# A hybrid MLA and linear-attention layer on eight cores: products on 64, 17 and 1 rows padded to 128 rows, and two rotary products joined into one

## The edit

Products that used fewer than 128 rows or 128 weight columns are brought to full tiles: the upper half of the rotary tiles (`kgT` in attention, `q_ropeT`, `q_m`, `krT_r`) is set to zero, the gate product takes all of `kgT` against a `WGA` that is zero outside rows 64 to 80, the one-row product with `onef` takes all rows of a column that is zero below the first, the linear attention computes the whole 128x128 score tile of a head at once, and the query's rotary and rotated columns stand side by side in `w_uq`, so that one product of 128 columns replaces two of 64; DVE then multiplies once and adds the two halves. Each tile is zeroed once: `WGA`, `kgT` and `q_m` by DVE, `q_ropeT` and `krT_r` by POOL.

```diff
@@ pa_pool
+            e.wait_ge(s_init, 3)
             e.dma_start(out=WGA[64:81, :], in_=w_ga).then_inc(s_wkg, 16)
@@ pa_pe, keys_gates
-                    e.matmul(PS[6][0:T, 400 + j:401 + j], lhsT=rb_r[G % 2][0:1, j * 128:j * 128 + T], rhs=onef[0:1, 0:1],
+                    e.matmul(PS[6][0:T, 400 + j:401 + j], lhsT=rb_r[G % 2][:, j * 128:j * 128 + T], rhs=onef[:, 0:1],
@@ g_pe, gate and attn
-                e.matmul(PS[3][0:T, :], lhsT=kgT[64:81, s * 128:s * 128 + T], rhs=WGA[64:81, :], start=True, stop=True,
+                e.matmul(PS[3][0:T, :], lhsT=kgT[:, s * 128:s * 128 + T], rhs=WGA, start=True, stop=True,
...
-                    e.matmul(PS[5][:, c + 64:c + 128], lhsT=kT, rhs=qT[:, 64:128], start=h == 0, stop=True, skip_group_check=True)
-                    i = e.matmul(PS[5][0:64, c:c + 64], lhsT=kT[:, 0:64], rhs=qT[:, 0:64], start=False, stop=True,
+                    i = e.matmul(PS[5][:, h * 128:(h + 1) * 128], lhsT=kT, rhs=qT, start=h == 0, stop=True,
@@ q_pool
             e.dma_start(out=WUQ, in_=w_uq_t.rearrange("p (k n) -> p k n", k=4)).then_inc(s_wuq, 16)
+            e.wait_ge(s_p, p_at[("r", 23)] + 1)
+            e.memset(q_ropeT[64:128], 0.0).then_inc(s_init, 1)
@@ q_pe
-                px, pxr = PS[4 + n % 2 * 2][0:64, 0:N], PS[5 + n % 2 * 2][0:64, 0:N]
                 for c in range(4):
-                    e.matmul(px, lhsT=WUQ[:, c, h * 192 + 128:h * 192 + 192], rhs=c_qnT[:, c, t0:t0 + N], start=c == 0,
-                             stop=c == 3, skip_group_check=True)
-                for c in range(4):
-                    i = e.matmul(pxr, lhsT=WUQ[:, c, 1536 + h * 64:1600 + h * 64], rhs=c_qnT[:, c, t0:t0 + N], start=c == 0,
-                                 stop=c == 3, skip_group_check=True)
+                    i = e.matmul(PS[4 + n % 2 * 2][:, 0:N], lhsT=WUQ[:, c, h * 256 + 128:h * 256 + 256], rhs=c_qnT[:, c, t0:t0 + N],
+                                 start=c == 0, stop=c == 3, skip_group_check=True)
@@ q_dve
-                dve_step(e.tensor_tensor(out=ta[0:64, 0:N], in0=px, in1=ROPQ[0:64, 0, t0:t0 + N], op=ALU.mult))
-                k = dve_step(e.tensor_tensor(out=tb[0:64, 0:N], in0=pxr, in1=ROPQ[0:64, 1, t0:t0 + N], op=ALU.mult))
+                k = dve_step(e.tensor_tensor(out=ta[:, 0:N], in0=PS[4 + n % 2 * 2][:, 0:N], in1=ROPQ[:, t0:t0 + N], op=ALU.mult))
                 e.wait_ge(d_self, k)
-                e.tensor_tensor(out=q_ropeT[0:64, h, t0:t0 + N], in0=ta[0:64, 0:N], in1=tb[0:64, 0:N],
+                e.tensor_tensor(out=q_ropeT[0:64, h, t0:t0 + N], in0=ta[0:64, 0:N], in1=ta[64:128, 0:N],
@@ c_pool
                     e.wait_ge(s_qlat, 4)
+                    for i in range(3):
+                        e.memset(krT_r[i][64:128, :], 0.0).then_inc(s_init, 1)
@@ c_pe
-                e.matmul(PS[v % 3][:, lo:512], lhsT=kgT[0:64, ks], rhs=q_ropeT[0:64, h, q_cols(a, s)], start=False,
+                e.matmul(PS[v % 3][:, lo:512], lhsT=kgT[:, ks], rhs=q_ropeT[:, h, q_cols(a, s)], start=False,
...
-                        e.matmul(PS[v % 3], lhsT=q_m[0:64, q, :], rhs=krT_r[c % 3][0:64, :], start=False, stop=True,
+                        e.matmul(PS[v % 3], lhsT=q_m[:, q, :], rhs=krT_r[c % 3], start=False, stop=True,
...
-            e.wait_ge(s_qm, 3)
+            e.wait_ge(s_qm, 5)
+            e.wait_ge(s_init, 8)
@@ c_dve
+            e.memset(q_m[64:128], 0.0).then_inc(s_qm, 1)
+            e.memset(kgT[64:128, :], 0.0).then_inc(s_qm, 1)
             e.wait_ge(s_qlat, 5)
             e.tensor_copy(out=ckvn[0:64, :], in_=PSB[2][0:64, 0:512]).then_inc(s_qm, 1)
```

More of the change, by code:

```diff
@@ L104, in build_consts @@
     c, s = rope_tables(own)
-    ropeq = np.zeros((128, 2 * NOWN), np.float32)
-    ropeq[0:64, 0:NOWN] = np.concatenate([c, c], axis=1).T
-    ropeq[0:64, NOWN:] = np.concatenate([-s, s], axis=1).T
+    ropeq = np.zeros((128, NOWN), np.float32)
+    ropeq[0:64] = np.concatenate([c, c], axis=1).T
+    ropeq[64:128] = np.concatenate([-s, s], axis=1).T
     return cf, cb, np.ascontiguousarray(ropek), ropeq
@@ L130, in build_program @@
     ropek = din("ropek", [128, 17 * 128])
-    ropeq = din("ropeq", [128, 2 * NOWN])
+    ropeq = din("ropeq", [128, NOWN])
     gvec = din("gvec", [128, 74])
@@ L357, in latent_sums @@
                 i.then_inc(s_csum, 1)
-            e.wait_ge(s_init, 3)
+            e.wait_ge(s_init, 5)
             x_sums(0)
@@ L424, in pa_dve @@
             e.memset(ones, 1.0).then_inc(s_init, 1)
-            e.memset(onef, 1.0).then_inc(s_init, 1)
-            e.memset(kgT[64:96, :], 1.0).then_inc(s_init, 1)
+            e.memset(onef, 0.0).then_inc(s_init, 1)
+            e.memset(WGA, 0.0).then_inc(s_init, 1)
+            e.memset(kgT[64:128, :], 1.0).then_inc(s_init, 1)
+            e.wait_ge(s_init, 2)
+            e.memset(onef[0:1, :], 1.0).then_inc(s_init, 1)
             e.wait_ge(s_const, 48)
@@ L955, in build_program @@
         c_qnT = A.at(mix_at, (4, NOWN), BF16)
-        ROPQ = A.at(mix_at + 8704, (2, NOWN), F32)
+        ROPQ = A.at(mix_at + 8704, (NOWN,), F32)
         cqf_r = [[A.at(t_at + m * 2048, (512,), F32) for m in range(4)],
@@ L963, in build_program @@
         sgb_r = [hole(0, i * 2048, (512,), F32) for i in range(2)]
-        ta_r = [[A.at(t_at + x * 4096 + i * 2048, (512,), F32) for i in range(2)] for x in range(2)]
+        ta_r = [A.at(t_at + i * 2048, (512,), F32) for i in range(2)]
         rsq = lnv
@@ L977, in q_sp @@
             e.wait_ge(s_p, p_at[("u", 16, 7)] + 1)
-            e.dma_start(out=ROPQ, in_=ropeq.rearrange("p (a n) -> p a n", a=2)).then_inc(s_rope, 16)
+            e.dma_start(out=ROPQ, in_=ropeq).then_inc(s_rope, 16)
         def q_pool(e):
@@ L1085, in q_pe @@
                 for c in range(4):
-                    i = e.matmul(pbank(("n", n))[:, 0:N], lhsT=WUQ[:, c, h * 192:h * 192 + 128], rhs=c_qnT[:, c, t0:t0 + N],
+                    i = e.matmul(pbank(("n", n))[:, 0:N], lhsT=WUQ[:, c, h * 256:h * 256 + 128], rhs=c_qnT[:, c, t0:t0 + N],
                                  start=c == 0, stop=c == 3, skip_group_check=True)
@@ L1141, in q_dve @@
                 e.wait_ge(s_px, n + 1)
[L1142 to L1143 removed]
+                ta = ta_r[n % 2]
                 if n >= 2:
                     e.wait_ge(s_qr, n - 1)
[L1146 to L1147 removed]
+                k = dve_step(e.tensor_tensor(out=ta[:, 0:N], in0=PS[4 + n % 2 * 2][:, 0:N], in1=ROPQ[:, t0:t0 + N], op=ALU.mult))
                 e.wait_ge(d_self, k)
[L1149 removed]
+                e.tensor_tensor(out=q_ropeT[0:64, h, t0:t0 + N], in0=ta[0:64, 0:N], in1=ta[64:128, 0:N],
                                 op=ALU.add).then_inc(s_qr, 1)
@@ L1340, in sample_step @@
                                      skip_group_check=True)
-                        e.matmul(PS[v % 3][:, 0:16], lhsT=q_m[0:64, q, :], rhs=kgT[0:64, new], start=False, stop=True,
+                        e.matmul(PS[v % 3][:, 0:16], lhsT=q_m[:, q, :], rhs=kgT[:, new], start=False, stop=True,
                                  skip_group_check=True).then_inc(s_ssc, 1)
@@ L1398, in c_pe @@
             e.wait_ge(s_qs, 4)
+            e.wait_ge(s_init, 11)
             for t, (a, s) in enumerate(SETS):
@@ L2058, in _prep_inputs @@
         "w_kg_t": rows(np.concatenate([w_in[:, 1024:1088], w_in[:, 3136:3152]], axis=1)),
-        "w_uq_t": rows(np.concatenate([w_uq.reshape(512, 1536), w_rot], axis=1)),
+        "w_uq_t": rows(np.concatenate([w_uq.reshape(512, 8, 192), w_rot.reshape(512, 8, 64)], axis=2).reshape(512, 2048)),
         "w_ukT": f32(g("w_uk").transpose(2, 1, 0).reshape(128, 4096)),
```

1 line of the change is left out of this document (removed).

## The program it belongs to

```
z = rms_norm(h) @ w_in                       # split into c_q, c_kv, k_r, q_g, k_g, v_g, gate (rank 16), r_g
q = rms_norm(c_q) @ w_uq                     # 8 heads of 128 + 64; the 64 are rotated (rope)
s = q_lat . ckv + q_rope . k_r               # scores: 512 latent (or 128 expanded) columns plus 64 rotary ones
o_mla = softmax(s * scale, block mask) @ ckv
log_a = log_sigmoid(gate @ w_ga + b_ga) / 16
o_gla = linear attention: masked (q exp(b)) (k exp(-b))^T v + q exp(b) S, S carried over tokens
h += rms_norm(concat(o_mla, o_gla) @ w_out);  h += rms_norm(SwiGLU);  h += sigmoid(h @ w_pg) * (p @ w_ple)
```

## The kernel as it stood

| | |
|---|---|
| median of 3 runs | 2245.67 us (2242.57 to 2246.35) |
| profiled execution | 2264.01 us |
| its span (slowest core, core 4) | 2262.5 us; all cores 2222.5 to 2262.5 us |
| busy | PE 2120.9 us (94%), PEld 1022.5 us, DVE 614.9 us, ACT 610.1 us, POOL 169.2 us |
| chain that ended last | PE 85%, DMA 8%, DVE 3%, ACT 2%, issue 2% |
| stages on core 4 | linear attention about 185 to 478 us, output gates to 537, queries to 592, attention to 935, the rest to the end |

### Its profile

How to read it: one execution, slowest core, us unless ns; L and a number is a source line. 1 busy time by engine, 2 the same in 40 slices (tenths; PEclk the granted TensorE clock), 3 DMA queues, 4 the chain that set the end, 5 groups by cost and what they waited for, 6 DMA issues and landing times.

```text
span 2262.5 us, 35574 instructions; the slowest of 8 cores (2222.5 to 2262.5 us)
## 1 busy us (share of the span) xinstructions
PE 2120.9 (94%) x13510; PEld 1022.5 (45%) x13510; DVE 614.9 (27%) x1437; ACT 610.1 (27%) x1238; POOL 169.2 (7%) x317
## 2 busy tenths in 40 slices
PE   4979999989999999998999999999999999996799
PEld 2644444444443344344454444444444444443244
DVE  2843333345443343213611011011010000004533
ACT  2633454222354554433311011011011111113211
POOL 2000000100011122000010000000000000001000
PEclk9989999999899998999999999999999999998888
DMA  9950011633376686939563444333303343337811
GB/s 169 175 118 11 10 20 20 113 104 56 61 121 104 113 136 99 172 59 229 170 117 70 75 75 75 71 66 69 57 10 56 74 77 70 60 68 165 205 56 60
DMA packets 76932, 205.61 MB, mean 91 GB/s; under 512 B 12879, under 2 KB 21600, under 8 KB 75744
## 3 DMA queue, kind: packets, MB, share of 16 engines
q0 software_dynamic: 45488, 155.33, 40.4%
q1 hardware_dynamic: 31280, 48.01, 6.7%
HBM read 333.30 MB, written 25.31 MB: 159 GB/s over the span
## 4 chain that ended last, share of the span: by engine, by line
PE 85%; DMA 8%; DVE 3%; ACT 2%; issue 2%; POOL 0%; SPq 0%; DVEq 0%; ACTq 0%; POOLq 0%
PE ps L1767 28%; PE ps L1786 14%; PE ps L566 9%; PE ps L1813 4%; PE ps L1741 4%; DMA arena<-h_dram 3%; PE ps L1073 3%; PE ps L1292 2%; PE ps L1308 2%; DMA arena<-x_t 2%; PE ps L332 2%; PE ps L1290 1%; PE ps L1365 1%; PE ps L1309 1%; PE ps L1274 1%
## 5 line engine op out<-in xcount | busy, mean ns | idle before, releaser
L1767 PE MATMUL ps<-arena 128*128 128x512 bf16 (+1 forms) x4224 | 649.8, 317 | 1.2 <-DVE arena L1944 1.2
L1767 PEld LDWEIGHTS ps<-arena 128*128 128x128 bf16 x4224 | 316.3, 98 | 333.3 <-issue 1.6
L1786 PE MATMUL ps<-arena 128*128 128x512 bf16 (+1 forms) x2112 | 329.7, 317 | 0.0
L1786 PEld LDWEIGHTS ps<-arena 128*128 128x128 bf16 x2112 | 157.3, 98 | 164.2 <-issue 0.2
L566 PE MATMUL ps<-arena 128*128 128x512 bf16 (+1 forms) x960 | 221.4, 386 | 5.2 <-ACT arena L761 3.9
L1953 DVE TENSOR_TENSOR arena<-arena,ps 128x512 bf16<-128x512 f32 (+1 forms) x132 | 66.5, 530 | 548.6 <-ACT arena L1876 548.1
L1876 ACT ACTIVATE arena<-ps 128x512 f32<-128x512 f32 (+1 forms) x132 | 62.5, 474 | 566.0 <-PE ps L1767 565.9
L1813 PE MATMUL ps<-arena 128*128 128x512 bf16 (+1 forms) x768 | 148.0, 355 | 15.9 <-DVE arena L1981 15.9
L1916 DVE SCALAR_TENSOR_TENSOR arena<-arena 128x512 f32<-128x512 f32 (+1 forms) x64 | 48.7, 778 | 392.6 <-ACT arena L1824 392.6
L566 PEld LDWEIGHTS ps<-arena 128*128 128x128 bf16 (+1 forms) x960 | 92.7, 100 | 117.6 <-issue 18.6
L1846 ACT COPY arena<-ps 128x512 f32<-128x512 f32 (+1 forms) x96 | 44.4, 462 | 346.8 <-PE ps L1786 273.1
(11 more groups left out here) (237 smaller groups left out, 1940.9 us busy)
## 6 DMA issues: line engine op xcount, KB each, us to landing
arena<-w_gu_t POOLq DMA_DIRECT2D x88, 512.0 KB, 7.0
arena<-c_ft POOLq DMA_DIRECT2D x32, 512.0 KB, 5.8
arena<-c_tok POOLq DMA_DIRECT2D x32, 512.0 KB, 8.8
arena<-w_down_t POOLq DMA_DIRECT2D x32, 512.0 KB, 6.4
arena<-x_t POOLq DMA_DIRECT2D x16, 512.0 KB, 45.0
arena<-w_out_t POOLq DMA_DIRECT2D x16, 512.0 KB, 20.4
arena<-w_pg_t POOLq DMA_DIRECT2D x16, 512.0 KB, 44.1
y_outT<-arena SPq DMA_DIRECT2D x32, 256.0 KB, 2.0
```

The costliest lines, as they stand in the source:

```text
L1767: i = e.matmul(ps, lhsT=slot(place[t])[:, k, :], rhs=fT[:, k, COL[c]], start=k == 0 and (x == 0 or c != "R"), stop=k == 15, skip_group_che ...
L1786: i = e.matmul(PS[ix % 5][:, 0:WID[c]], lhsT=slot(place[t])[:, k % 16, :], rhs=act[:, k, :], start=k == 0, stop=k == 43, skip_group_check= ...
```

## Timing with the edit

The edit saved 2.7% of the run time.

The changed kernel is faster: the ratio to the kernel before is 0.9729, 95% interval [0.9674, 0.9785], and 0.9701 [0.9684, 0.9718] when it was timed again. The kernel before has a median of 2245.5 us beside it. Forecast: 2182 us. The profiled execution took 2177.74 us, with a span of 2176.2 us on its slowest core, now core 0; cores lie between 2162.8 and 2176.2 us, at a granted clock of 0.973 to 0.978.

The account below looks back on a forecast made before the run. PE, busy 94% of the span, was taken as the bound. Attention 35, queries 19.8 and linear attention 9.8, less 0.3, make 64 us off the 2245.7 us median: 2182 us, own range 2174 to 2190, overall 2167 to 2203.

Parts of the forecast that it names:

- The price of a change of tile: On PE, each change between 64 and 128 rows costs a fixed 0.1 us or so that no wait names.
- Attention: Attention's score products: 46.4 us of steps go, 11.6 return as waits, net 35 us gained.
- New waits: PE in attention reaching ACT's and DVE's results earlier: 3.2 us masked sets, 6.4 at L1365, 2 other handoffs.
- masked 256-column set: Near the diagonal in attention, PE will wait 0.4 us for the mask, 8 times: 3.2 us.
- the third rival: In attention, new waits lower PE's clock and about 11 us are lost: 2193 us; chance 0.11.
- Queries: Query products: 1.72 us an n instead of 2.81, last eight n 7 instead of 9.4; 19.8 us gained together.
- linear attention: Linear attention's scores gain 7.2 us, steps behind and ahead of the gate 1.8 and 0.9; 9.8 together.
- The start of attention: DVE's two added memsets, about 2.3 us, fit its 2.28 us idle ahead of the ckvn copy; 0.3 us lost.
- no idle time at the first expansion: Sign to look for in the profile after: PE does not wait at attention's first expansion.
- POOL's memset: Zeroing q_ropeT ahead of attention's weight loads takes 7.5 to 11.8 us, hidden, costing 0; POOL late had chance 0.11.
- the threshold of 14.5 us: At attention's first expansion, PE stalls for weights once POOL's memset exceeds 14.5 us; each further us costs one.
- The estimate of 18.9 us: POOL's memset of q_ropeT at 2.6 cycles an element would take 18.9 us, making the sum 4 us worse.

Follow-up runs that it names:

- E1: Changed kernel with the prompt's rotary score product alone back on rows 0 to 63; attention took 335.4 us against 298.9 (median of cores).
- e3: Changed kernel with linear attention's gate product alone back on 17 rows; step behind it 317 ns against 216, stage 316.2 us against 312.4.
- e5: Kernel before, with the rotary products ahead of the plain ones at odd n, halving the changes of tile; queries took 50.9 us instead of 53.7.
- e7: Changed kernel with the samples' value products issued behind the next set's products; attention took 287.7 us, 11.2 less.
- E8: Changed kernel with the zeroing of kgT and q_m moved from DVE to POOL; start of attention took 3.2 us instead of 3.9.
- E4: Changed kernel with POOL's zeroing of q_ropeT done three times in a row; start of attention went from 3.9 to 11.4 us.

## Looking back

### Why the prediction was right, and where it was not

**The price of a change of tile** was right, in amount and in place: 96 ns in, 103 out, independent of the columns that stream through and, within 2 ns, of whether the small product had 64 rows or 17 (93 and 96 ns for 64 columns of weights), gone where the tiles are full, and on 96 rows. E1, e3 and e5 show it by putting changes back and by taking them away.

**Attention** came to -37.8 us for -35, out of terms that were each off. By the median steps the prompt's 192 sets gave 192 x 0.21 = 40.3 us and the samples 32 x 0.096 = 3.1, in all 43.4 where the forecast had 46.4: on the way out of the samples' product, which the forecast counted as gain, PE mostly waits for copies, and the mean step there went from 580 to 652 ns. New waits were sized at 11.6. Measured are 6.6 in waits of at least 0.1 us, and about 2.2 in shorter hesitations ahead of L1308 in the two narrow sets (mean steps, without the waits just counted, of 98 and 135 ns where the products need 56 and 109, 32 of each). Of those 6.6, L1365 has 3.1 and L1308 1.6, where the forecast had 6.4 and 3.2 (all of its 3.2 for the masked 256-column set, which has 1.2); 2.6 stand at the value expansion L1279, which it did not name, and the samples' outputs L1375 gave 0.6 back. These terms make 34.6 us; the 3.2 beyond them are about what the clock can have given back, which the forecast's sum left out. So the mechanism, that PE arrives earlier at results that come no earlier, holds, but that the sum came within 3 us of the measurement is in part luck: its terms were off both ways.

**The clock** went against the third rival: by the granted clock attention had 18.2 us at 1.2 GHz on the median core before and 9.2 after, worth up to half of the difference, 4.5 us. What PE did before such a fall is seen on core 0:

```profile
651.52 0.17 PE L1341 MATMUL ps<-arena 128*128 128x16 bf16 x1
654.25 0.81 PE L1365 MATMUL ps<-arena 128*128 128x512 bf16 x3 [2.56 <-ACT arena L1450]
...
656.02 0.63 PE L1309 MATMUL ps<-arena 128*128 128x512 bf16 x1
656.45 0.63 PE L1290 MATMUL ps<-arena 128*128 128x512 bf16 x1
```

PE had stood 2.56 us, and then the steps are 0.43 us. Why shorter products left fewer such stretches although the waits grew is not settled; moving the longest waits away (e7) left 5.4 us, and putting the small products back (e1) gave 24.5.

**Queries** and **linear attention** came as forecast, -19.1 for -19.8 and -10.3 for -9.8, by the same steps: 1.73 us an n for 1.72, 7.1 us for the last eight for 7, 0.23 us for the linear scores. For linear attention the steps are the better evidence: in nine other runs with the full gate product the stage took 312.7 to 315.6 us, so that its gain lies between 7 and 10 us. The addition across partitions cost what an addition of that size cost before, 0.69 us.

**The start of attention** is the step that failed: 0.3 us was taken, and 1.0 came out. "Hidden, but with nothing to spare" left out what lies between DVE's instructions: 0.16 and 0.39 us of issue ahead of the two memsets turned 2.30 us of work into 2.85, and the copy came out behind its inputs. It also overlooked that PE stood for this copy already before the change, 0.67 or 1.05 us, so that its sign, no idle time at the first expansion, could not come, and whatever made the copy late went straight into the stage. E8 shows the place: without the memsets 0.7 of it is gone, and most of the rest is the clock of the cores before the change.

**POOL's memset** took 7.35 us, close to the lower of the two bounds, 7.5, and is hidden with some 10 us to spare. E4 confirms the order of memset, load and PE; the threshold of 14.5 us hangs on the load's time, and came out between 14 and 17. The estimate of 18.9 us was wrong: 2.6 cycles an element hold, in the Trainium skill (GPSIMD Engine Reference, Performance versus the Vector engine), for operations with two inputs. The same section gives 1.03 cycles for loops bound by the ports alone; my estimate from that figure, 8704 x 1.03 at 1.2 GHz, is 7.5 us, and the 7.35 us of the trace agree.

### What to carry to other kernels

Where PE is busy throughout, look at the start-to-start of neighbouring products and not at idle time: a small product between full ones cost 0.2 us here that no wait named, and zero rows removed it; the other order of two groups halved it. When such a gain arrives, the next limit is the work that was sized for the slower PE: list its waits and move the products that now come too early, which gave another 0.5% here. An operation put into a gap of another engine needs the time between instructions as well as its own.

### What was not expected of the hardware

A product on 96 rows paid nothing and one on 17 rows as much as one on 64. Two of 64 rows in a row paid next to nothing either: in the kernel before, the samples' new-token values (64 rows) followed their 64-row score after 227 ns; after the change their score is full and the same step is 312 ns, so four of the 32 padded products saved nothing. POOL wrote 0.84 ns an element where DVE took 0.86. And DVE's multiplication of 128 rows took 0.69 us where 64 rows took 0.67: twice the rows were free.
